# Where eight adaLN modulation blocks are computed, and in which order their transfers stand in one weight stream

**Profiler page.** One profiled execution on the slowest core, in us unless ns is written; L12 is line 12 of the kernel. 1 busy time (PEld: TensorE's weight loads), 2 busy tenths in 40 slices (PEclk: granted clock), 3 DMA queues, 4 the chain that ended last, 5 costly groups with the idle time before them and its releaser, 6 DMA issues.

```text
span 412.9 us, 6520 instructions; the slowest of 8 cores (404.0 to 412.9 us)
## 1 busy us (share of the span) xinstructions
PE 372.6 (90%) x2060; PEld 287.6 (70%) x2060; DVE 285.2 (69%) x538; ACT 193.3 (47%) x303; POOL 13.7 (3%) x32
## 2 busy tenths in 40 slices
PE   3634899999999999999978999999899999899993
PEld 1423796787778768669458999854578788688872
DVE  2456775876876767868176889875437889968853
ACT  4333653334234224322377532563546777476621
POOL 2000000000000000000002602000000000000000
PEclk9955999999999999999996999999699999988886
DMA  7999999999999999999999669559999999999001
GB/s 181 321 339 329 333 323 325 327 308 331 331 333 327 334 332 334 340 333 338 325 334 326 222 233 325 158 213 277 333 335 344 333 336 344 334 338 348 32 0 51
DMA packets 17026, 120.35 MB, mean 291 GB/s; under 512 B 1889, under 2 KB 2017, under 8 KB 2530
## 3 DMA queue, kind: packets, MB, share of 16 engines
q1 hardware_dynamic: 16994, 119.95, 87.8%
HBM read 119.42 MB, written 0.52 MB: 290 GB/s over the span
## 4 chain that ended last, share of the span: by engine, by line
PE 62%; DMA 16%; DVE 11%; issue 5%; ACT 3%; SPq 1%; DVEq 0%; ACTq 0%
DMA raw<-ada 12%; PE pgu L1339 10%; PE py L1392 6%; PE pgu L1511 6%; PE pgu L1467 5%; PE pgu L1468 5%; PE pgu L1472 5%; DMA raw<-dn 4%; PE pgu L1337 4%; PE py L1542 3%; PE ph L1404 3%; PE py L1371 2%; PE py L1370 2%; PE py L1369 2%; DVE w_lo L767 2%
## 5 line engine op out<-in xcount | busy, mean ns | idle before, releaser
L767 DVE TENSOR_TENSOR w_lo<-raw,w_hi 128x2048 fp32r<-128x2048 f32 x53 | 120.4, 2286 | 17.3 <-ACT w_hi L461 17.1
L1339 PE MATMUL pgu<-h,w_hi 128*128 128x384 f32 x352 | 112.1, 384 | 8.1 <-DVE w_lo L773 8.1
L461 ACT ACTIVATE w_hi<-raw 128x2048 fp32r<-128x2048 f32 (+1 forms) x57 | 104.1, 1847 | 10.6 <-DMA raw<-gu 6.6
L1337 PE MATMUL pgu<-h,w_lo 128*128 128x192 f32 x308 | 79.0, 256 | 0.7 <-DVE h L902 0.7
L1339 PEld LDWEIGHTS pgu<-h,w_hi 128*128 128x128 f32 x352 | 65.4, 191 | 12.7 <-issue 12.7
L782 DVE SCALAR_TENSOR_TENSOR raw<-raw,silu_c 128x1024 f32<-128x1024 f32 x40 | 48.5, 1221 | 23.5 <-DMA raw<-ada 23.4
L1337 PEld LDWEIGHTS pgu<-h,w_lo 128*128 128x128 f32 x308 | 59.4, 193 | 1.0 <-issue 1.0
L1392 PE MATMUL py<-raw,hf_buf 128*128 128x512 f32 x88 | 42.5, 607 | 1.3 <-DMA raw<-dn 1.3
L1467 PE MATMUL pgu<-w_hi,h 128*128 128x512 f32 x88 | 37.2, 423 | 0.0
L1511 PE MATMUL pgu<-work,raw 128*128 128x192 f32 (+1 forms) x224 | 35.3, 321 | 1.7 <-ACT work L540 1.7
L1511 PEld LDWEIGHTS pgu<-work,raw 128*128 128x128 f32 x224 | 35.0, 198 | 1.9 <-issue 1.9
(11 more groups left out here) (216 smaller groups left out, 444.8 us busy)
## 6 DMA issues: line engine op xcount, KB each, us to landing
raw<-ada SPq DMA_DIRECT2D x36, 1024.0 KB, 15.1
raw<-gu SPq DMA_DIRECT2D x22, 1024.0 KB, 15.5
raw<-dn SPq DMA_DIRECT2D x22, 1024.0 KB, 17.0
raw<-g SPq DMA_DIRECT2D x22, 1024.0 KB, 17.1
raw<-w_in SPq DMA_DIRECT2D x7, 1024.0 KB, 12.5
raw<-w_out SPq DMA_DIRECT2D x4, 1024.0 KB, 8.6
x_own_sb<-x_own SPq DMA_DIRECT2D x1, 512.0 KB, 4.6
y<-x_own_sb SPq DMA_DIRECT2D x2, 256.0 KB, 2.4
```

The source lines that it names most:

```text
L461: act_fn(split_of(b)[0][:, first:end], src[:, first:end], ACT.Copy).then_inc(hi_r, 1)
L767: TTo(lo, raw_at(b)[0], hi.bitcast(F32), ALU.subtract).then_inc(lo_r, 1)
L1337: mm(to, wlo[:, w], h_hi, start=False, stop=False)
L1339: last = mm(at, whi[:, w], h_k, start=k == 0, stop=k == KT - 1)
```

**Old kernel.**

- time, 2 runs: 412.74 us median (411.43 to 414.04)
- profiled execution: 414.74 us; span 412.9 us on the slowest core, 404.0 on the fastest
- busy: TensorE, VectorE, ScalarE: 372.6, 285.2, 193.3 us
- first feed-forward: about 24 to 208 us
- mixer: in-projection and convolution, attention, out-projection: about 218 to 260, 260 to 272, 272 to 286 us
- second feed-forward: first product 299.39 us, last about 406 us
- DMA share 250:264, 264:274, 274:284, 284:294 us: 0.96, 0.17, 0.92, 1.01
- block of `raw`, issue to landing, 250:315 us: 5.0 us shortest, 14.9 median
- normalised tokens for the second feed-forward written (VectorE L873): 292.85 us, 0.75 long
- TensorE for the group of modulation 8: 3.64 us at 292.73, 1.26 at 298.20, 1.07 at 305.05, turning 1.84 at 314.67

**Reference program.**

```python
def reference(x, c, ada_w, ada_b, norm_pre, norm_post, ...):          # x (1, 1024, 1024), c (1, 1024)
    mod = (silu(c) @ ada_w + ada_b).reshape(B, 9, 1, 1024)            # 9 modulations of 1024
    def sublayer(x, i, fn):
        shift, scale, gate = mod[:, 3 * i], mod[:, 3 * i + 1], mod[:, 3 * i + 2]
        h = rms_norm(x, norm_pre[i]) * (1.0 + scale) + shift
        return x + RES_WEIGHTS[i] * gate * rms_norm(fn(h), norm_post[i])
    x = sublayer(x, 0, swiglu 1)                                      # D_FF 2816
    x = sublayer(x, 1, token_mixer)         # in-projection, conv width 31 + LayerNorm, windowed attention, out-projection
    x = sublayer(x, 2, swiglu 2)
    return x
```

**Change tried.** VectorE takes four blocks of modulations 6 and 7 (LATE) just ahead of the post-norm behind the out-projection instead of in the first feed-forward, and all four blocks of modulation 8 (ADA8), one in each of the first four units of the second feed-forward; the third group of TensorE is gone. `silu_c` is no longer overwritten, and the groups' rows go to other buffers. In the stream one block of the second group and three of LATE stand ahead of the output weights, the fourth of LATE behind the other three of the group, and the blocks of modulation 8 among the units of the second feed-forward. The low split of block ("g2", 1, 1) moves into the convolution taps, both splits of ("dn", 1, 0) into the second feed-forward, and three products with no use (keep_busy) stand ahead of the transposes.

```diff
@@ -62,7 +62,7 @@
 ADA = KT // 2
 
 
-ROW_MODS = {0: (0, 1, 2, 3), 5: (0, 1, 2, 3), 6: (2, 3), 7: (2, 3), 8: (0, 1, 2, 3)}
+ROW_MODS = {0: (0, 1, 2, 3), 5: (0, 1, 2, 3), 6: (2, 3), 7: (2, 3)}
 PAIR = 2 * P
 
 
@@ -104,8 +104,10 @@
 ADA1_AT = 4
 ADA2 = ada_blocks(6, 7)
 ADA0 = ada_blocks(0, 1)
-ADA1 = [[]] * ADA1_AT + spread(ada_blocks(2, 3, 4) + ADA2[0:2] + ADA2[4:6], NF - 1 - ADA1_AT) + [[]]
-GATE1, GATE_2 = ada_blocks(5), ada_blocks(8)
+ADA1 = [[]] * ADA1_AT + spread(ada_blocks(2, 3, 4), NF - 1 - ADA1_AT) + [[]]
+LATE = ADA2[0:2] + ADA2[4:6]
+GATE1 = ada_blocks(5)
+ADA8 = [[b] for b in ada_blocks(8)] + [[]] * (NU - ADA)
 
 
 CONV_DVE, CONV_PE = (0, 1, 2), (3,)
@@ -114,16 +116,16 @@
 
 POOL_DIAG = [n % 5 in (1, 3) if n < DIAGS else n % 4 == 1 for n in range(PE_TAPS)]
 
-GROUPS = [GATE1, ADA2[2:4] + ADA2[6:8], GATE_2]
+GROUPS = [GATE1, ADA2[2:4] + ADA2[6:8]]
 MIX = [*GROUPS[0], ("in", 0), ("in", 1), ("in", 2), ("in", 3), ("g2", 0, 0), ("g2", 0, 1), ("in", 4), ("g2", 1, 0), ("in", 5),
-       ("g2", 1, 1), ("in", 6), ("out", 2), ("out", 3), ("out", 0), ("out", 1), ("dn", 1, 0), *GROUPS[1], *GROUPS[2]]
+       ("g2", 1, 1), ("in", 6), GROUPS[1][0], *LATE[:3], ("out", 2), ("out", 3), ("out", 0), ("out", 1), *GROUPS[1][1:], LATE[3], ("dn", 1, 0)]
 
 STREAM = [ADA0[n] for n in (0, 4, 1, 5, 2, 6)] + [("gu", 0), ADA0[7], ADA0[3], ("gu", 1)]
 for unit in range(NF):
     STREAM += unit_down(unit) + unit_blocks(0, unit) + ADA1[unit]
 STREAM += MIX
 for unit in range(NU):
-    STREAM += [b for b in unit_blocks(1, unit) if b not in MIX]
+    STREAM += ADA8[unit] + [b for b in unit_blocks(1, unit) if b not in MIX]
 AT = {b: n for n, b in enumerate(STREAM)}
 WEIGHTS = [b for b in STREAM if b[0] not in ("ada", "in", "out") and b[:2] != ("dn", 0)]
 WN = {b: n for n, b in enumerate(WEIGHTS)}
@@ -134,7 +136,7 @@
 
 HALVED = (("gu", 0), ("gu", 1))
 EARLY = ("g2", 1, 0)
-AHEAD = (EARLY, ("g2", 1, 1), ("dn", 1, 0))
+AHEAD = (EARLY, ("g2", 1, 1))
 
 
 def build_program():
@@ -184,7 +186,6 @@
         th, sg, a_f = sb("th", [P, 2 * P]), sb("sg", [P, 2 * P]), sb("a_f", [P, 2 * P])
         hf_buf = sb("hf_buf", [P, 2 * 2 * TOK[0]])
         hf = hf_buf[:, :].rearrange("p (n t) -> p n t", n=2)
-        mod_rows = silu_c
         more_diags = sb("more_diags", [P, 3 * P])
         tap_homes = ([work[:, n * P:(n + 1) * P] for n in range(12)] + [more_diags[:, n * P:(n + 1) * P] for n in range(3)]
                      + [a_f[:, 0:P], a_f[:, P:2 * P], gs[:, 0:P], us[:, 0:P]])
@@ -193,6 +194,8 @@
         u_buf = x_halo[:, 0:CT * (HALO + OWN)].rearrange("p (c t) -> p c t", c=CT)
         codd, ln_root = x_halo[:, 768:768 + OWN], x_halo[:, 896:896 + OWN]
         cacc = sb("cacc", [P, CT, OWN])
+        mod_rows = ((cacc[:, :, :].rearrange("p c t -> p (c t)"), hf_buf[:, 0:D // 2]),
+                    (x_halo[:, 0:D // 2], x_halo[:, D // 2:D]))
 
         q_buf = hf_buf[:, 0:512].rearrange("p (c g t) -> p c g t", c=2, g=4)
         v_tok = hf_buf[:, 512:768].rearrange("p (c d) -> p c d", c=2)
@@ -319,7 +322,7 @@
 
             if g == 0:
                 return (ph[:, 512:1024] if i < 2 else bank(3))[:, i % 2 * PAIR:(i % 2 + 1) * PAIR]
-            return (None, pgu, ph)[g][:, i * PAIR:(i + 1) * PAIR]
+            return pgu[:, i * PAIR:(i + 1) * PAIR]
 
         def own_bank(jj):
 
@@ -376,7 +379,7 @@
 
         def mods_at(m, j=KT - 1):
 
-            return {1: (3, 4, 6, 8)[j // 2], 2: 9, 3: 10, 4: 11, 5: 14, 6: 15, 7: 16, 8: 17}[m]
+            return {1: (3, 4, 6, 8)[j // 2], 2: 9, 3: 10, 4: 11, 5: 12, 6: 15, 7: 16, 8: 17}[m]
 
         def wait_split(eng, b):
 
@@ -486,16 +489,12 @@
             def first_group(half):
 
                 a.wait_ge(row_mm, PE_ADAS.index(GROUPS[0][2 * half + 1]) + 1)
-                a.wait_ge(ada_used, 2 * len(DVE_ADAS))
-                at = slice(half * 512, (half + 1) * 512)
-                act_fn(mod_rows[:, at], (ph[:, 512:1024], bank(3))[half], ACT.Copy).then_inc(grp_r, 1)
+                act_fn(mod_rows[0][half], (ph[:, 512:1024], bank(3))[half], ACT.Copy).then_inc(grp_r, 1)
 
             def group_rows(g):
 
                 a.wait_ge(row_mm, PE_ADAS.index(GROUPS[g][-1]) + 1)
-                a.wait_ge(col_mm, ADA + g)
-                width = PAIR * len(GROUPS[g])
-                act_fn(mod_rows[:, 0:width], (None, pgu, ph)[g][:, 0:width], ACT.Copy).then_inc(grp_r, 1)
+                act_fn(x_halo[:, :], pgu[:, 0:PAIR * len(GROUPS[g])], ACT.Copy).then_inc(grp_r, 1)
 
             def load_table(fn):
 
@@ -589,8 +588,6 @@
                             split_hi(b)
                         if f and n == 0:
                             act2_hi(f - 1)
-                    if f == 1:
-                        group_rows(2)
                     a.wait_ge(g2_mm, 2 * f + 2)
                     if f:
                         a.wait_ge(sg2_r, f)
@@ -746,7 +743,6 @@
                               bias=lnb_col[:, ct:ct + 1], scale=lng_col[:, ct:ct + 1])
             last.then_inc(lth_r, 1)
             load_table(ACT.Sqrt)
-            split_hi(("dn", 1, 0))
             post_norm(1)
             group_rows(1)
             pre_norm(2)
@@ -949,8 +945,7 @@
                             split_lo(b)
                         if f and n == 0:
                             act2_lo(f - 1)
-                    if f == 2:
-                        modulation(8, 0, KT, 2)
+                    adas(ADA8[f])
                     if f == GATE2 - 1:
                         gate_diag(2)
 
@@ -1151,6 +1146,8 @@
             glu(2)
             conv_taps(10)
             glu(3)
+            conv_taps(8)
+            split_lo(("g2", 1, 1))
             conv_taps(TAPS * CT)
             alibi(0)
             alibi(1)
@@ -1160,7 +1157,6 @@
                 last = STT(cacc[:, ct, :], ph[:, 512:640], -1.0 / CONV, cacc[:, ct, :], ALU.mult, ALU.add)
             last.then_inc(cen_r, 1)
             weights(1)
-            split_lo(("g2", 1, 1))
             dve.wait_ge(lroot_r, 1)
             TS(ln_var[:, :], ph[:, 640:768], 1.0 / CONV, EPS, ALU.mult, ALU.add)
             one(nc.vector.reciprocal(ln_r[:, :], ln_root[:, :]))
@@ -1180,7 +1176,7 @@
             STT(ybuf[:, 512:1024], ybuf[:, 512:1024], 1.0, ybuf[:, 0:512], ALU.add, ALU.mult).then_inc(lf_r, 1)
             dve.wait_ge(gb_mm, 2)
             nc.vector.tensor_copy(gate_b[:, :], pgu[:, 1024:2048]).then_inc(gb_r, 1)
-            split_lo(("dn", 1, 0))
+            adas(LATE)
             residual(1)
             third_input()
             modulation(6, KT // 2, KT, 1)
@@ -1234,6 +1230,11 @@
                     if j % 4 == 3:
                         last.then_inc(th_mm, 1)
 
+            def keep_busy(dst, count):
+
+                for _ in range(count):
+                    mm(dst[:, 0:2 * P], ident[:, :], dist[:, :, :].rearrange("p c k -> p (c k)"), start=True, stop=True)
+
             def halo_total(n):
 
                 pe.wait_ge(fold_r, 2)
@@ -1265,7 +1266,7 @@
             def group_cols(g, cols):
 
                 for j in cols:
-                    last = mm(mod_cols[:, j:j + 1], mod_rows[:, j * P:(j + 1) * P], ones[:, 0:1], start=True, stop=True)
+                    last = mm(mod_cols[:, j:j + 1], mod_rows[g][j // 4][:, j % 4 * P:(j % 4 + 1) * P], ones[:, 0:1], start=True, stop=True)
                 return last
 
             def group_down(g):
@@ -1473,10 +1474,6 @@
                         last.then_inc(g2_mm, 1)
                     if f:
                         down2(f - 1)
-                    else:
-                        group_mm(2, range(3, 4))
-                    if f == 1:
-                        group_down(2)
                     if f == GATE2:
                         gate(2)
                 down2(NU - 1)
@@ -1604,11 +1601,9 @@
                 out_rows(kt)
             group_mm(1, range(1, 4))
             group_down(1)
-            group_mm(2, range(0, 2))
+            keep_busy(ph, 3)
             pe.wait_ge(gb_r, 2)
             transposes(2)
-            pe.wait_ge(mods_r, mods_at(7))
-            group_mm(2, range(2, 3))
             ffn2()
 
     return nc
```

**Outcome.** Slower: a run takes 5.1% more time than it did.

The changed kernel takes 433.45 us (median; 431.06 to 437.97) against 412.07 us of the kernel before in the same comparison: ratio 1.0514, interval 1.048 to 1.0547. It is slower by 5.1%, some 21 us, where 8.5 were forecast. The profiled execution took 433.55 us, with spans of 423.0 to 431.7 us by core; core 2 is the slowest.

The account below looks back on a forecast made before the run. It took TensorE to bound the first feed-forward, and VectorE to hold the post-norm and the second feed-forward's first units. -1.5 + 7 + 4 - 3, plus about 2 for clock and DMA, made 8.5 on 412.7: 421.2 us, between 412 and 428.

Parts of the forecast that it names:

- the mechanism of the fourth block: Ahead of the post-norm: the fourth block's transfer takes the third's ring slot, so it is issued only when the third is used up.
- VectorE would be over-full in the first units of the second feed-forward: First four units: busy 27.89 of 36 us before; four blocks of 2.44 and the split ask for more than 36.
- four blocks less in the first feed-forward: First feed-forward, TensorE nearly always busy: taking four modulation blocks away gives back about 1.5 us at most.
- split moved ahead of the attention bias: Mixer: the split moves from an idle place of VectorE into the convolution taps, putting 2.3 us onto the path.
- post-norm held by the fourth block: Behind the gate copy: waiting for and using the fourth block starts the post-norm at about 297.6 instead of 286.42.
- from post-norm to the first product of the second feed-forward: Transposes at about 304.8 instead of 296.30; third group's row products (about 1.3 us) no longer behind them; -4.0 us.
- the second feed-forward: +4 for VectorE, -3 for TensorE, +2 for clock and DMA: Second feed-forward: over-full VectorE costs 4 us, third group's remaining work off TensorE returns 3, lower clock and DMA add about 2.
- a start 7 us late: Second feed-forward: the shifted split, late post-norm and dropped third-group products together leave it some 7 us late.
- the landing of the fourth block: Ahead of the post-norm: the fourth block's transfer takes at least 5 us and 1 us more behind its two neighbours.
- The step from there to the second feed-forward: From post-norm to second feed-forward: 9.0 us, with the transposes following the normalised tokens.
- The term for VectorE, 4 us: First four units of the second feed-forward: modulation blocks and the moved split overfill VectorE, costing about 4 us.
- the forecast's two other terms: Second feed-forward: third group's remaining products and turning off TensorE return 3 us; lower clock and more DMA cost about 2.

**Why the change made the kernel slower, and where the forecast went wrong.**

**The main cause.** Work was put on VectorE at two places where something critical stands behind it. Four blocks of modulations 6 and 7 stand ahead of the post-norm, and the fourth can't even be requested before the third is used up, so VectorE sat idle for 9.1 us (core 2; 7.5 to 9.4 over the cores) with the whole post-norm behind it: the stretch from out-projection to post-norm went from 14.0 to 26.1 us. And the four blocks of modulation 8 stand ahead of the gate in the first four units of the second feed-forward, where TensorE's waits for that gate went from about 2 us to 8 to 13 us by core and the stretch from 109.2 to 117.0 us. The two causes were tested on two other chips, where TensorE is granted 0.81 of its clock from the mixer on and the whole change costs 9.6 us (438.73 against 429.1). There, taking only the fourth block later gave back 4.1 us, making only modulation 8's sums nearly free gave back 6.4, and all four late blocks back in the first feed-forward together with the nearly free sums gave back 10.2, all of it (428.52).

**Right in the forecast** were the direction and the mechanism of the fourth block: a transfer chained to its own reader by the ring of 8 buffers, in front of the post-norm. Right was also that VectorE would be over-full in the first units of the second feed-forward. The sizes were not:

| step, mean us | forecast | measured on the first chip |
|---|---|---|
| four blocks less in the first feed-forward | -1.5 | -0.7 |
| split moved ahead of the attention bias | +2.3 | +2.6 |
| post-norm held by the fourth block | +8.9 | +12.1 |
| from post-norm to the first product of the second feed-forward | -4.0 | -2.3 |
| the second feed-forward: +4 for VectorE, -3 for TensorE, +2 for clock and DMA | +3 | +7.7 |

The second to fourth rows are what the forecast called a start 7 us late; it was 12.4 from the in-projection on.

**The first step that failed is the landing of the fourth block.** It was put at 5 us and 1 us for two neighbours, and it took 9.0 on core 2 and 7.3 to 9.3 over the cores, mean 8.6. Six more requests went out in the 4 us behind it, and the one ahead of it was under way; which of them stretched it was not tested. So the post-norm came at 300.6 on the mean of the cores, where 297.6 was forecast.

**The step from there to the second feed-forward** was nearly right: 9.0 us were forecast, counted from the 13.0 of the kernel before on core 1 (12.2 on the mean), and it took 10.0. The forecast let the transposes follow the normalised tokens. But ScalarE copies the second group's rows behind the post-norm's root in its own order, at 302.70 on core 2, so TensorE's turning of them into columns and the three idle products also came after the wait. TensorE had stood idle for 6.2 us by then and was granted the lower level of its clock: the turning took 3.54 us, where the kernel before took 2.33. This row of work ended at 310.16, when the tokens had been ready since 309.55.

**The second step that failed, and the larger one, is the second feed-forward**, at +7.7 us on the mean where 3 were forecast, and some 9 against the six cores of the kernel before that had the full clock behind 360 us too (107.8 to 108.0; the two others had 0.81 there). The term for VectorE, 4 us, is too small: TensorE's waits for the gate alone grew by 8.2 us on the mean, and on the other chips the nearly free sums removed 5.4 us of this stretch. What the forecast's two other terms came to was not measured singly. The clock did fall, 0.93 in 314:340 where the kernel before had 1.00. The DMA stream did starve: the low split of the first down block had moved into this stage, one wait of SyncE for it took 17.4 us, and the DMA share was 0.75 in 314:340 where it had been 1.01; in 340:380 the weights then came at full DMA share while TensorE was busy 30.83 of 40 us, against 38.52 before. On the other chips that starving did not make TensorE's holes in the first units: with all late blocks back TensorE was busy 26.00 of 26 us with the sums nearly free and 23.73 with the full sums, beside a DMA share of 0.61 and 0.59. How much of the 7.7 the stream costs at the full clock was not tried.

**The first feed-forward** gave 0.7 up to the in-projection instead of 1.5. This was right in kind: it was held by TensorE.

**The split moved into the convolution taps** was forecast to put 2.3 us onto the path. On the first chip the stretch up to the out-projection is 2.6 us longer, which agrees but isn't a test. With TensorE at 0.81 of its clock the move alone left the time at 428.79 against 429.03, so there it is no part of the cause.

**What stays open** is how the 21 us of the first chip divide, since the undos ran where TensorE's clock is lower. The mean stretches put 9.8 us there between the out-projection and the second feed-forward and 7.7 behind; on the other chips they put 5.5 and 2.7 there, with the kernel whose split alone is moved (428.79 us) in place of the kernel before. So the undos confirm both causes, in a smaller size. Taking all four late blocks back gives more than moving the fourth alone: the spans of the six cores at like clock were another 3.3 us shorter (427.0 against 430.3). Of this 1.7 is what the fourth costs in its new place, and the rest is open. With late blocks back and the sums nearly free the second feed-forward took 116.4 us on the mean, about as with the split moved alone (116.5), though TensorE has a group's work less. But four cores were granted only 0.80 to 0.81 of the clock in it; the four that had 0.85 and more, as all cores of the kernel with the split moved alone, took 114.6.

**What to carry to other kernels.**

In a ring of buffers, a block whose slot is freed by the reader's own previous block can't be prefetched: count the positions back by the ring's length, and if the same instruction stream stands at both ends, the full landing time is a wait. Put such work behind the critical instruction rather than ahead of it; here that alone gave 4.1 of 9.6 us. Then look what is critical next: in its new place the block stood ahead of the modulation factors and held ScalarE for 3.7 us.

A gap on an engine is worth only what fits before the next critical instruction arrives. At a TensorE clock of 0.81 three blocks of 2.4 us fitted with 2.8 us to spare and the fourth did not. At 1.00 the gap is shorter: an estimate from the first chip's rows puts the post-norm at 289.85 on core 2 (out-projection at 275.82 and the 14.03 us of the kernel before), and the third block ended at 290.2. And work added to an engine that was busy 28 of 36 us shows up in what waits for it, not in its own busy share.

**What the runs showed of the hardware.**

The kernel before takes 412 us on one chip and 429 on two others, and in the traces the granted clock of TensorE is where they differ. On the page's row of the clock by 40 slices, the first line is the kernel before on the first chip, the second the kernel with only the split moved, which takes the same time as the kernel before, on another:

```profile
PEclk9955999999999999999996999999699999988886
```

```profile
PEclk9855699999999999999968888888788888888998
```

In the second it is 0.81 of the full 2.4 GHz in 227:305 and in 309:390, and a stretch that TensorE bounds is longer: from the out-projection's first product to the post-norm 16.93 us against 14.03. The Trainium skill names in "TensorE: Matmul & The Clock Gate", section "Seeing it yourself", a third state at 13/16 of the clock (81.2%) that a peak-current limit of the card brings; the 0.81 of these rows is that value. The first chip's rows show 1.00 in the same stretches with all eight cores at work, up to 360 us; from there on two of its cores, 0 and 1, also show 0.81 (the 8s at the end of the first line are core 1's), while the other six have 1.00 in 360:400. The price of the change differs with it: it cost 21 us where TensorE was at 1.00 and 9.6 us where it was at 0.81.
